# A mixture-of-experts kernel: rows scattered to their slots in DRAM once, in place of a gather for every expert

### What is the reference?

```python
for l in range(DEPTH):
    mod = (c_act @ w_ada[l] + b_ada[l])[:, None, :]
    shift1, scale1, gate1, shift2, scale2, gate2 = jnp.split(mod, 6, axis=-1)
    h = x * (1 + scale1) + shift1
    y = hybrid_mixer(h, ...)
    x = layer_norm(DEEPNORM_ALPHA * x + gate1 * y, ln1_g[l], ln1_b[l])
    h = x * (1 + scale2) + shift2
    f = swiglu(h, ...) if l % 2 == 0 else top2_moe(h, ...)
    x = layer_norm(DEEPNORM_ALPHA * x + gate2 * f, ln2_g[l], ln2_b[l])

def top2_moe(h, router_w, router_b, wg, wu, wd):
    logits = (t @ router_w) + router_b
    top_v, top_i = lax.top_k(logits, 2)
    gates = jax.nn.softmax(top_v, axis=-1)
    combine = jnp.sum(one_hot(top_i, 8) * gates[..., None], axis=1)
    for e in range(8):
        out = out + combine[:, e:e + 1] * swiglu(t, wg[e], wu[e], wd[e])
```

### What does the change do?

In layer 0 ScalarE's queue fills seven of the eight blocks of a new DRAM tensor, `x_rows`, with the finite values of `ada_bias`. After routing, Pool computes for every token two row numbers, expert x 128 + slot (a token without such a place gets a spare row of its own), and scatters the two tiles of `yv` with four indirect DMAs. Each later expert's rows are then a plain load from Pool's queue, issued once the transposes of the expert before are done. The token product stays for expert 7 and the overflow items. `xn_rows` and its two stores go.

```diff
+        x_rows = nc.dram_tensor("x_rows", [E * P + 2 * T, D], F32, kind="Internal").ap()
@@ Pool, behind the routing
             pool.wait_ge(routed, 1)
+            held = pads[:, 0, :, E:]
+            pool.tensor_scalar(x_void[:, 0, :], token_no[:, :], float(E * P - 1), None, ALU.add)
...
+            link(pool.tensor_tensor(x_code[:, 1], x_code[:, 1], held, ALU.mult))
...
+            for k in range(2):
+                for t in range(TT):
+                    ins = pool.tensor_copy(x_row_i[2 * t + k][:, :], x_code[:, k, t, 1:2])
+            link(ins)
+            pool.wait_ge(rows_stored, 16)
+            for t in range(TT):
+                for k in range(2):
+                    pool.indirect_dma_start(x_rows[:, :], bass.IndirectOffsetOnAxis(x_row_i[2 * t + k][:, 0:1], 0),
+                                            yv[:, t, :], None).then_inc(x_stored, 16)
+
+            def slot_load(i):
+                pool.dma_start(slot_rows[:, :], x_rows[i * P:(i + 1) * P, :]).then_inc(slot_rows_full, 16)
+
+            pool.wait_ge(x_stored, 16 * 2 * TT)
+            slot_load(1)
...
-            pool.wait_ge(rows_stored, 16 * TT)
-            for i in range(1, E):
-                pool.wait_ge(row_ready, i)
-                pool.indirect_dma_start(slot_rows[:, :], None, xn_rows[:, :],
-                                        bass.IndirectOffsetOnAxis(row_i[:, 0:1], 0)).then_inc(slot_rows_full, 16)
+            for i in range(2, E):
+                pool.wait_ge(xg_mm, 3 + i)
+                slot_load(i)
@@ ScalarE, mixer of layer 0
                 if l == 0:
+                    act.dma_start(x_rows[P:E * P, :].rearrange("(e p) d -> p e d", p=P),
+                                  ada_bias[:, :].rearrange("p (a d) -> p a d", a=1).to_broadcast([P, E - 1, D])).then_inc(rows_stored, 16)
                     act.dma_start(router_w[:, :, :], a["moe_router_w"][0].rearrange("(c p) e -> p c e", p=P)).then_inc(rt_loaded, 16)
@@ ScalarE, behind layer 1's mixer
-            for t in range(TT):
-                act.wait_ge(xn_ready, TT * 2 + t + 1)
-                act.dma_start(xn_rows[t * P:(t + 1) * P, :], yv[:, t, :]).then_inc(rows_stored, 16)
@@ VectorE
-            link(slot_tokens(0, 2))
...
-                    if k == 6:
-                        build_sel(i + 1)
-                    if k == 18:
-                        slot_tokens(i + 1, 5)
-                        dve.tensor_scalar(row_i[:, :], ps[:, 5, 0:1], -1.0, 0.0, ALU.add, ALU.max).then_inc(row_ready, 1)
+                    if k == 6 and head and not tail:
+                        build_sel(i)
                     if k == 18 and not tail:
+                        slot_tokens(i, 5).then_inc(slot_known, 1)
@@ TensorE
-            tokens(0, 2)
...
-                    if j == 1:
-                        tokens(i + 1, 5)
+                    if j == 1 and not tail:
+                        tokens(i, 5)
```

More of the change, by code:

```diff
@@ L203, in trunk @@
         code_sum = sb("code_sum", [P, TT], stack=route)
+        x_code = sb("x_code", [P, 2, TT, E], stack=route)
+        x_none = sb("x_none", [P, 2, TT], stack=route)
+        x_void = sb("x_void", [P, 2, TT], stack=route)
         route.close()
@@ L237, in trunk @@
         slot_token = sb("slot_token", [P, ITEMS + 1])
-        row_i = sb("row_i", [P, 1], I32)
-        xn_rows = nc.dram_tensor("xn_rows", [T, D], F32, kind="Internal").ap()
+        x_row_i = [sb(f"x_row_i{k}", [P, 1], I32) for k in range(2 * TT)]
+        x_rows = nc.dram_tensor("x_rows", [E * P + 2 * T, D], F32, kind="Internal").ap()
         y_rows = nc.dram_tensor("y_rows", [(E - 1) * P, D], F32, kind="Internal").ap()
@@ L349, in trunk @@
         conv_ready, conv_sq, conv_scaled = sem("conv_ready"), sem("conv_sq"), sem("conv_scaled")
-        gstd_ready, grr_ready = sem("gstd_ready"), sem("grr_ready")
+        grr_ready = sem("grr_ready")
         yc_mm, yc_ready = sem("yc_mm"), sem("yc_ready")
@@ L361, in trunk @@
         sel_ready, token_mm, selt_ready = sem("sel_ready"), sem("token_mm"), sem("selt_ready")
-        rows_stored, row_ready, slot_rows_full = sem("rows_stored"), sem("row_ready"), sem("slot_rows_full")
+        rows_stored, slot_known, slot_rows_full = sem("rows_stored"), sem("slot_known"), sem("slot_rows_full")
+        x_stored = sem("x_stored")
         y_rows_ready, y_rows_full, y_added = sem("y_rows_ready"), sem("y_rows_full"), sem("y_added")
@@ L663, in _ @@
             pool.wait_ge(routed, 1)
+            held = pads[:, 0, :, E:]
+            pool.tensor_scalar(x_void[:, 0, :], token_no[:, :], float(E * P - 1), None, ALU.add)
+            pool.tensor_scalar(x_void[:, 1, :], token_no[:, :], float(E * P + T - 1), None, ALU.add)
+            pool.tensor_scalar(rank[:, :], e_no[:, :], float(P), None, ALU.mult)
+            link(pool.tensor_scalar(held, place[:, :, 0:E], float(P), None, ALU.is_lt))
+            link(pool.tensor_tensor(held, held, chosen[:, :, :], ALU.mult))
@@ new lines, in _ @@
+            pool.memset(pads[:, 0, :, E:E + 1], 0.0)
+            for t in range(TT):
+                ins = pool.tensor_tensor(x_code[:, 1, t, :], rank[:, :], place[:, t, 0:E], ALU.add)
+            link(ins)
+            link(pool.tensor_tensor(x_code[:, 1], x_code[:, 1], held, ALU.mult))
+            for k, q, back in ((0, 1, 1), (1, 2, 2), (2, 1, 4)):
+                link(pool.tensor_tensor(pads[:, q, :, E:], pads[:, k, :, E:], pads[:, k, :, E - back:2 * E - back], ALU.add))
+            link(pool.tensor_scalar(pads[:, 2, :, E:], pads[:, 1, :, E:], 1.0, None, ALU.is_equal))
@@ new lines, in _ @@
+            link(pool.tensor_tensor(x_code[:, 0], x_code[:, 1], pads[:, 2, :, E:], ALU.mult))
+            for width in (4, 2, 1):
+                link(pool.tensor_tensor(x_code[:, :, :, 0:width], x_code[:, :, :, 0:width], x_code[:, :, :, width:2 * width], ALU.add))
+            link(pool.tensor_tensor(x_code[:, 1, :, 0:1], x_code[:, 1, :, 0:1], x_code[:, 0, :, 0:1], ALU.subtract))
+            for k in range(2):
+                ins = pool.tensor_scalar(x_none[:, k, :], x_code[:, k, :, 0], 0.0, None, ALU.is_equal)
@@ new lines, in _ @@
+            link(ins)
+            link(pool.tensor_tensor(x_none[:, :, :], x_none[:, :, :], x_void[:, :, :], ALU.mult))
+            for k in range(2):
+                for t in range(TT):
+                    ins = pool.tensor_tensor(x_code[:, k, t, 1:2], x_code[:, k, t, 0:1], x_none[:, k, t:t + 1], ALU.add)
+            link(ins)
+            for k in range(2):
+                for t in range(TT):
+                    ins = pool.tensor_copy(x_row_i[2 * t + k][:, :], x_code[:, k, t, 1:2])
+            link(ins)
@@ L695, in _ @@
             pool.tensor_copy(plan_i[:, :], plan_f[:, :]).then_inc(plan_ready, 1)
-            pool.wait_ge(rows_stored, 16 * TT)
-            for i in range(1, E):
-                pool.wait_ge(row_ready, i)
-                pool.indirect_dma_start(slot_rows[:, :], None, xn_rows[:, :],
-                                        bass.IndirectOffsetOnAxis(row_i[:, 0:1], 0)).then_inc(slot_rows_full, 16)
+            for i in range(2, E):
+                pool.wait_ge(xg_mm, 3 + i)
+                slot_load(i)
             pool.wait_ge(y_rows_ready, 1)
-            pool.wait_ge(rows_stored, 16 * (TT + E - 1))
+            pool.wait_ge(rows_stored, 16 * E)
             for t in range(TT):
@@ L1166, in item @@
                                 act.wait_ge(unit_used, i * E_UNITS + (FF_UNITS + E_UNITS))
-                                act.wait_ge(rows_stored, i * 16 + 16 * TT)
+                                act.wait_ge(rows_stored, i * 16 + 16)
                             for half in range(2):
@@ L1732, in slot_tokens @@
             def slot_tokens(i, bank):
-                dve.wait_ge(token_mm, i + 1)
+                dve.wait_ge(token_mm, i - E + 2)
                 return dve.tensor_scalar(slot_token[:, bass.ds(i, 1)], ps[:, bank, 0:1], -1.0, None, ALU.add)
-            link(slot_tokens(0, 2))
             def item(i, head, tail):
@@ L1782, in item @@
                             hidden_lo(i * E_STEPS + (FF_STEPS + j), ps[:, 2, :].rearrange("p (f n) -> p f n", f=4))
-                    if k == 6:
-                        build_sel(i + 1)
-                    if k == 18:
-                        slot_tokens(i + 1, 5)
-                        dve.tensor_scalar(row_i[:, :], ps[:, 5, 0:1], -1.0, 0.0, ALU.add, ALU.max).then_inc(row_ready, 1)
+                    if k == 6 and head and not tail:
+                        build_sel(i)
                     if k == 18 and not tail:
+                        slot_tokens(i, 5).then_inc(slot_known, 1)
+                        dve.wait_ge(slot_known, i - E + 2)
                         dve.tensor_scalar(sel_t[:, 0, :], slot_no[:, :], slot_token[:, bass.ds(i, 1)], None, ALU.is_equal)
@@ L2321, in gather @@
             def gather(i):
-                pe.wait_ge(sel_ready, i + 1)
+                pe.wait_ge(sel_ready, i - E + 3)
                 for c in range(KC):
```

### What did one profiled run look like?

The page is one execution under the profiler, slowest core; times in us unless marked ns, Lnnn a source line. Parts: engine busy times, 40 slices in busy tenths (PEclk is TensorE's granted clock), DMA queues, the critical chain, the costliest instruction groups (busy, mean ns, idle before and its releaser), DMA issues.

```text
span 1403.8 us, 20187 instructions
## 1 busy us (share of the span) xinstructions
PE 1384.4 (99%) x7002; PEld 1146.6 (82%) x7002; DVE 1248.5 (89%) x1378; ACT 1022.3 (73%) x1307; POOL 77.2 (6%) x123
## 2 busy tenths in 40 slices
PE   8999999999999999999999999999999999999996
PEld 5867999997967888888888888888888888888885
DVE  7896888877999988999998898999899889999998
ACT  3464445454566888888888888888898888888884
POOL 1000000000015300000000000000000000003200
PEclk9999999999999999999999999999999999999998
DMA  9996697976765999999999999999999999999970
GB/s 370 415 408 249 220 364 289 353 271 243 269 239 212 385 364 372 393 383 365 381 388 366 369 398 371 373 389 390 366 379 394 364 370 391 372 375 391 413 301 32
DMA packets 204695, 482.19 MB, mean 344 GB/s; under 512 B 5812, under 2 KB 30548, under 8 KB 204640
## 3 DMA queue, kind: packets, MB, share of 16 engines
q1 hardware_dynamic: 200272, 470.30, 88.7%
q0 software_dynamic: 1584, 5.77, 1.0%
q10 hardware_dynamic: 2784, 5.41, 1.0%
HBM read 475.69 MB, written 5.77 MB: 343 GB/s over the span
## 4 chain that ended last, share of the span: by engine, by line
PE 93%; DVE 4%; DMA 2%; ACT 1%; issue 0%; SPq 0%; POOL 0%; ACTq 0%; DVEq 0%
PE ps L2006 27%; PE ps L2008 27%; PE ps L2007 27%; PE ps L2202 2%; PE ps L2391 2%; PE ps L2026 2%; DMA raw<-in_w_ada_dram 2%; PE ps L2218 1%; PE ps L2154 1%; DVE ada_acc L1238 1%; DVE cv L1450 0%; PE ps L2341 0%; PE ps L1937 0%; PE ps L1935 0%; PE ps L1984 0%
## 5 line engine op out<-in xcount | busy, mean ns | idle before, releaser
L1630 DVE TENSOR_TENSOR low<-raw,w_hi 128x1024 fp32r<-128x1024 f32 x448 | 532.5, 1220 | 24.8 <-ACT w_hi L1005 16.6
L1005 ACT ACTIVATE w_hi<-raw 128x1024 fp32r<-128x1024 f32 x448 | 470.4, 1062 | 84.2 <-PE ps L2008 79.3
L2007 PE MATMUL ps<-low,h_hi 128*128 128x512 f32 x904 | 351.9, 389 | 0.0
L2006 PE MATMUL ps<-w_hi,h_lo 128*128 128x512 f32 x680 | 269.5, 396 | 0.0
L2008 PE MATMUL ps<-w_hi,h_hi 128*128 128x512 f32 x680 | 265.3, 390 | 0.0
L2007 PE MATMUL ps<-low,hid_hi 128*128 128x512 f32 x528 | 205.7, 390 | 0.0
L2007 PEld LDWEIGHTS ps<-low,h_hi 128*128 128x128 f32 x904 | 169.9, 188 | 34.1
L1630 DVE TENSOR_TENSOR low<-raw,e_hi 128x1024 fp32r<-128x1024 f32 x112 | 136.8, 1221 | 19.7 <-ACT e_hi L1005 19.5
L2008 PEld LDWEIGHTS ps<-w_hi,h_hi 128*128 128x128 f32 x680 | 127.6, 188 | 27.4
L2006 PEld LDWEIGHTS ps<-w_hi,h_lo 128*128 128x128 f32 x680 | 127.7, 188 | 25.0
L1630 DVE TENSOR_TENSOR low<-raw,hx_lo 128x1024 fp32r<-128x1024 f32 x112 | 136.6, 1220 | 3.7
(11 more groups left out here) (420 smaller groups left out, 2294.7 us busy)
## 6 DMA issues: line engine op xcount, KB each, us to landing
raw<-in_moe_w_gate_dram SPq DMA_DIRECT2D x56, 2048.0 KB, 8.8
raw<-in_moe_w_up_dram SPq DMA_DIRECT2D x56, 2048.0 KB, 9.1
raw<-in_moe_w_down_dram SPq DMA_DIRECT2D x56, 2048.0 KB, 8.6
raw<-in_w_ada_dram SPq DMA_DIRECT2D x20, 2048.0 KB, 11.7
raw<-in_ffn_w_gate_dram SPq DMA_DIRECT2D x11, 1024.0 KB, 7.9
raw<-in_ffn_w_up_dram SPq DMA_DIRECT2D x11, 1024.0 KB, 10.2
raw<-in_ffn_w_down_dram SPq DMA_DIRECT2D x11, 1024.0 KB, 5.0
raw<-in_w_ada_dram SPq DMA_DIRECT2D x16, 512.0 KB, 10.3
```

Source lines behind the costliest of these rows:

```text
L1005: act.activation(e_hi[k % ERING], raw[moe_slot(m)][:, (k % 4) * UNIT:(k % 4 + 1) * UNIT], ACT.Copy).then_inc(unit_hi, 1)
L1630: dve.tensor_tensor(low[moe_slot(m)][:, part], raw[moe_slot(m)][:, part], e_hi[k % ERING].bitcast(F32), ALU.subtract).then_inc(unit_lo, 1)
L2006: pe.matmul(o, x_lo, hi, start=first, stop=False, skip_group_check=True)
L2007: pe.matmul(o, x_hi, lo, start=False, stop=False, skip_group_check=True)
```

### What were the times without the change?

| | |
|---|---|
| median of three runs | 1407.15 us (1405.5 to 1410.19) |
| span of the profiled execution | 1403.8 us |
| TensorE matmul busy | 1384.4 us (99%) |
| VectorE busy | 1248.5 us (89%) |
| ScalarE busy | 1022.3 us (73%) |
| Pool busy | 77.2 us (6%) |
| DMA | 482.19 MB, mean 344 GB/s |
| chain that ended last, by engine | PE 93%, DVE 4%, DMA 2%, ACT 1% |

### What was expected?

TensorE was taken to bound the experts, and a chain hanging on a weight load, with DMA engines full, layer 0. 1407.15 - 2.9 + 6 = 1410.3, a little more for delayed loads: 1410.8 us, range 1403.5 to 1417.

### Did it help?

Change in run time: +1.4%.

The changed kernel takes 1427.63 us (median of four runs, 1427.46 to 1428.91) against 1406.99 us before: a ratio of 1.0144, 95% interval 1.013 to 1.0158. It is slower by 20.6 us. The profiled execution spans 1425.6 us against 1403.8 us.

What follows compares the result with a forecast made beforehand.

Steps and rivals of the forecast that it cites:

- follow each other 0.23 us apart: In the experts: TensorE sets the time, its matmuls 0.23 us apart at full clock, its queue never waiting for a load.
- Gain of 2.9 us from eight token products: In the experts: eight of nine token products go, each occupying TensorE for 0.36 us, 2.9 us in all, on the path.
- Price of 6 us for the early fill of `x_rows`: In layer 0: the 3.67 MB fill shares full DMA engines with a weight load and delays the chain some 6 us.
- two thirds of the fill fall ahead of the landing: In layer 0: of the fill's 8.9 us of all engines, some 6 us fall before the weight load lands.
- Scatter, Pool's operations and plain loads hide: At about 435 us and later: Pool's small operations, four scatters (2 MB) and the plain loads should hide; no cost.
- some sixty more: On Pool at about 435 us: the change brings some sixty small operations, which should hide.
- A sum of small terms, 1410.8 us: Whole kernel: 1407.15 - 2.9 + 6 = 1410.3 us, a little more for the next loads, also delayed, gives 1410.8 us.

### Why was the prediction wrong?

The prediction gave 1410.8 us, with 1403.5 to 1417 as its range. Measured were 1427.63 us against 1406.99, a ratio of 1.0144 (1.013 to 1.0158). Point by point:

- **The matmuls of the experts "follow each other 0.23 us apart", taken as a constant.** This is the step that failed. The sum had a term for each operation added or removed, and none for the operations that stay. But the four new row-number tiles, 4 bytes each, take 32 bytes each in place of one tile, and move the operand tiles `w_hi`, `h_hi`, `h_lo`, `hid_hi` and `hid_lo` by 96 bytes off the multiples of 2048 bytes on which all large operands of the experts' products stood. The interval between 512-column matmuls grew from 227 to 235 ns in the rows read, 5 ns on average, at a granted clock of 1.00 in both kernels. An expert grew from 119.2 to 121.4 us with its token product gone, an estimated 20.6 us over eight experts; that the whole difference is 20.6 us as well is chance, as the smaller terms below nearly cancel. This is the main cause, and it is shown from both sides: the kernel before with nothing but 96 unused bytes put ahead of these tiles took 1427.31 us, and the changed kernel with its four row-number tiles made into one, so that every operand tile stood at its old address, took 1405.55 us (ratio to before 0.9995, 0.9986 to 1.0004).
- **Gain of 2.9 us from eight token products, the small matmuls that turned an expert's selection into row numbers.** Right: with the tiles in their old places an expert took 118.83 us in place of 119.20, 0.37 us a product against the 0.36 that was read.
- **Price of 6 us for the early fill of `x_rows`, which shares the DMA engines with a modulation load in layer 0.** Right in kind: the load lands 2.4 to 2.9 us later (76.54 us in the changed kernel and 77.04 us in it with the tiles in their old places, against 74.11) and the chain waits for it. Too high in size: it was assumed that two thirds of the fill fall ahead of the landing, but only about 1 of its 3.67 MB did, as the fill is spread over 26.8 us beside the loads. What the sum lacked is the clock: TensorE sat idle for 3.2 us behind the late load, the granted clock was 0.5 for 3.4 us after it, and the chain lost another 0.8 us there: 3.2 to 3.7 us in all, in the two traces. With the tiles 128 bytes off in both, the fill issued in the dense layer instead let the load land 2.2 us sooner, and the kernel took 2.3 us less.
- **Scatter, Pool's operations and plain loads hide.** Right, though Pool executed 33 instructions more than before (156 against 123) and not some sixty more: the first plain load was issued at 471.91 us, its user began at 509.9, and with the tiles in place no cost of this work shows in the time.
- **A sum of small terms, 1410.8 us.** With the tiles in place, the gain and the price came to 1405.55 us against 1406.89, no difference that can be measured. That is inside the predicted range and 5 us under the sum; the layout was outside of what the prediction had looked at. The diff shows one `[P, 1]` tile leave and four come ahead of `w_hi`, and the kernel holds two tiles that set places: `half_pad`, 512 bytes that nothing reads, without which `w_hi` would stand at 185856, and `ring_pad`, which ends where the first ring slot begins, at 2048. That was the hint that the places are chosen.

The Trainium skill, page SBUF — State Buffer, section Operand start alignment, says that an operand must start at a multiple of its element size, and of that rule: "This is about legality, not speed". The addresses here all keep that rule, as each is a multiple of 32, and the time still differed by 20 us.

Open is the mechanism within the chip. Shown is that moving only the tiles loaded as weights in the down products by 96 bytes slows these products (227 to 235 ns; 1418.38 us, one run), and that shifts of all later tiles by 64, 96 and 128 bytes cost about 12, 20 and 19 us (64 bytes from one run; the 128 bytes in the changed kernel, whose own terms nearly cancel). Whether a smaller step than 2048 would be free, and whether the relation to other tiles or the address itself counts, wasn't tried. Nor was it tried whether TensorE's own reads set the pace, or their meeting with what ScalarE and VectorE write to the moved tiles. An unchanged distance between the two operands is not enough: `w_hi` and `h_hi` moved by the same 96 bytes, and the mean duration of their products, which overlap their neighbours, still rose from 390 to 393 ns. Some products even became faster in the changed kernel (256 columns, 290 to 286 ns), where `h_hi` and `w_hi` had moved, so a rule for the loaded operand alone would not cover all rows.

### What carries over to other kernels?

A change that adds or removes even a 4-byte tile can move every tile allocated behind it. Compare the addresses of TensorE's operand tiles before and after, and gather small tiles in one, as the run with 1405.55 us did, or put them behind the large ones. When instructions that were not touched change their mean duration in the profile, ask for the layout first: a run of the old kernel with nothing but the shift answers it. And before such a run, find out what step the old places have in common; a shift to another round number (here 128) tests only that number.

### What was not expected of the hardware?

- 64 to 128 bytes in the start addresses of operands slowed the 512-column fp32r matmuls of an expert by an estimated 1.5% (64 bytes) to 2.3% (96 bytes), and by 3.5% in the rows read, 227 to 235 ns, with no wait, no idle time and no lower granted clock to show for it.
- A late load can cost more than its delay: 3.23 us of idle TensorE were followed by 3.4 us at a granted clock of 0.5, and the chain lost another 0.8 us there. A second such stretch stands at 432.4 us in the changed kernel; it is at 431.3 us in the kernel before with only the hidden tiles moved too, so it doesn't belong to the change alone.
- The same move made some products slightly faster. These are 256-column products of the dense layer, where `w_hi` (moved) and `low` (not moved) are loaded and `h_hi` (moved) is streamed. First the changed kernel:

```profile
L2047 PE MATMUL ps<-h_hi,low 128*128 128x256 f32 x320 | 91.6, 286 | 0.0
L2049 PE MATMUL ps<-h_hi,w_hi 128*128 128x256 f32 x320 | 89.9, 281 | 0.0
```

and the changed kernel with the tiles in their old places, equal to the kernel before:

```profile
L2048 PE MATMUL ps<-h_hi,low 128*128 128x256 f32 x320 | 92.7, 290 | 0.0
L2050 PE MATMUL ps<-h_hi,w_hi 128*128 128x256 f32 x320 | 90.5, 283 | 0.0
```

290 to 286 and 283 to 281 ns: so multiples of 2048 are not best for every product. The mixers' weight tile `w_mix` stood off these multiples before already (200192) and moved by the same 96 bytes; its products became faster too, 283 to 280 ns.
- The changed kernel's small operations on Pool, 0.2 us each when the first of them run, often took 1 us and more later (0.24 us at 438.77, 1.05 at 445.68), while VectorE was splitting weights; why was not tested, and off the path it cost nothing.
